# A decoder step on eight cores: attention masks added by VectorE in the pass that takes the row maximum

## The diff under test

The mask matmuls go. VectorE adds the mask to the scores in PSUM, in place, and takes the maximum of the sums in the same instruction, `tensor_tensor_reduce`: out = (in0 * 1.0) + in1, and the accumulated maximum, starting from NEG, goes to one column. A unit of A takes two such instructions, one for each component, where one `tensor_reduce` did both. The waits for the mask tables move from TensorE to VectorE, and the load of A's table waits for B's last bias rather than B's last scores.

```diff
@@ sync
                 if not ahead and n == 3 * (NG + 1) + 1:
-                    sp.wait_ge(s_s, BH)
+                    sp.wait_ge(s_bias, BH)
                     sp.dma_start(mask[:, 0:SEQ], d["c_causal"]).then_inc(s_mask, 16)
@@ tensor, kind == "score", B
-                        pe.wait_ge(s_mask, 16)
...
-                            nc.tensor.matmul(out, qz[:, g, n, :], kT[buf][:, pair, at * P:(at + w) * P],
-                                             start=True, stop=False)
-                            mm = nc.tensor.matmul(out, identb[:, :], mask[:, col:col + w * P], start=False, stop=True)
+                            mm = nc.tensor.matmul(out, qz[:, g, n, :], kT[buf][:, pair, at * P:(at + w) * P],
+                                                  start=True, stop=True)
@@ A
-                        pe.wait_ge(s_mask, 32)
...
-                                nc.tensor.matmul(out, qz[:, queries_at(NG + h // 2), 2 * (h % 2) + c, :],
-                                                 kT[buf][:, h % 2, b:b + 512], start=True, stop=False)
-                                mm = nc.tensor.matmul(out, identb[:, :], mask[:, b:b + 512], start=False, stop=True)
+                                mm = nc.tensor.matmul(out, qz[:, queries_at(NG + h // 2), 2 * (h % 2) + c, :],
+                                                      kT[buf][:, h % 2, b:b + 512], start=True, stop=True)
@@ vector, kind == "score"
-                    src = scores[:, :, :] if n >= BH else scores[:, :, :].rearrange(
-                        "p c n -> p (c n)")[:, 0:columns_of(n)]
-                    nc.vector.tensor_reduce(s[:, MAX:MAX + parts], src, AX.X, ALU.max).then_inc(s_step, 1)
-                    steps += 1
+                    dve.wait_ge(s_mask, 16 if n < BH else 32)
+                    flat = scores[:, :, :].rearrange("p c n -> p (c n)")[:, 0:columns_of(n)]
+                    for c in range(parts):
+                        src = flat if n < BH else scores[:, c, :]
+                        nc.vector.tensor_tensor_reduce(src, src, mask[:, 0:columns_of(n)], 1.0, NEG, ALU.add, ALU.max,
+                                                       s[:, MAX + c:MAX + c + 1]).then_inc(s_step, 1)
+                    steps += parts
```

## What the kernel has to compute

```python
# A, per block of 128 queries; SEQ = 1024 keys
mask = kpos[None, :] <= qpos[:, None]
sc = jnp.einsum('bqhce,bkhce->bchqk', qb, k).astype(jnp.float32) * ATTN_SCALE
p = jax.nn.softmax(jnp.where(mask, sc, -jnp.inf), axis=-1)
a = p[:, 0] - lam * p[:, 1]
return jnp.einsum('bhqk,bkhe->bqhe', a, vf)
# B, per dilated group
sc = jnp.where(mask[:, None], sc, -jnp.inf)
m = jnp.max(sc, axis=-1, keepdims=True)
p = jnp.exp(sc - m)
```

## Where the time went without the edit

| | before |
|---|---|
| median of 3 timed runs (lowest to highest) | 751.21 us (738.07 to 754.35) |
| span of the profiled execution, slowest core | 731.2 us |
| spans of the eight cores | 718.1 to 731.2 us |
| mean granted TensorE clock, eight cores | 0.980 to 0.989 |
| TensorE (PE) busy | 651.5 us, 89% |
| VectorE (DVE) busy | 273.1 us, 37% |
| ScalarE (ACT) busy | 219.7 us, 30% |
| GpSimd (POOL) busy | 84.0 us, 11% |

### One profiled run, no edit

One profiled execution on the slowest core, in us unless ns is written; L12 is line 12 of the kernel. 1 busy time (PEld: TensorE's weight loads), 2 busy tenths in 40 slices (PEclk: granted clock), 3 DMA queues, 4 the chain that ended last, 5 costly groups with the idle time before them and its releaser, 6 DMA issues. The chain is left out here.

```text
span 731.2 us, 13054 instructions; the slowest of 8 cores (718.1 to 731.2 us)
## 1 busy us (share of the span) xinstructions
PE 651.5 (89%) x5308; PEld 560.6 (77%) x5308; DVE 273.1 (37%) x767; ACT 219.7 (30%) x469; POOL 84.0 (11%) x100
## 2 busy tenths in 40 slices
PE   0389988899999999899899989897999879999995
PEld 0268866676887976797778967795877879999995
DVE  2944254464342064414433163411352443222102
ACT  3732343453232242324314242320243221000110
POOL 2440001232223112111110112000000000000000
PEclk9999998999999999999999999999899989999998
DMA  7564446777557645143314133004974758888880
GB/s 179 168 187 149 141 164 223 254 246 243 175 173 224 210 154 192 56 134 116 116 58 131 58 124 116 2 9 110 320 262 124 227 170 266 283 286 279 292 316 38
DMA packets 35020, 127.47 MB, mean 174 GB/s; under 512 B 5728, under 2 KB 9344, under 8 KB 31328
## 3 DMA queue, kind: packets, MB, share of 16 engines
q1 hardware_dynamic: 25200, 87.46, 36.5%
q0 software_dynamic: 9760, 39.16, 17.0%
HBM read 124.10 MB, written 7.96 MB: 181 GB/s over the span
## 5 line engine op out<-in xcount | busy, mean ns | idle before, releaser
L725 PE MATMUL p_z<-p_whi,h_hi 128*128 128x256 f32 x728 | 217.1, 298 | 37.9 <-DVE p_wlo L1072 16.8
L725 PE MATMUL p_z<-p_wlo,h_hi 128*128 128x256 f32 x728 | 208.4, 286 | 0.0
L725 PE MATMUL p_z<-p_whi,h_lo 128*128 128x256 f32 x728 | 207.8, 285 | 0.0
L725 PEld LDWEIGHTS p_z<-p_whi,h_hi 128*128 128x128 f32 x728 | 140.1, 192 | 60.1 <-issue 21.2
L725 PEld LDWEIGHTS p_z<-p_whi,h_lo 128*128 128x128 f32 x728 | 140.9, 194 | 0.1
L725 PEld LDWEIGHTS p_z<-p_wlo,h_hi 128*128 128x128 f32 x728 | 139.8, 192 | 0.0
L1472 PE MATMUL m_b<-m_h,ring 128*128 128x136 f32 x704 | 84.6, 284 | 3.9 <-DVE m_h L1587 3.9
L1472 PEld LDWEIGHTS m_b<-m_h,ring 128*128 128x128 f32 x704 | 84.1, 194 | 4.3 <-issue 4.0
L1072 DVE TENSOR_TENSOR p_wlo<-p_raw,p_whi 128x512 fp32r<-128x512 f32 x84 | 54.9, 689 | 43.5 <-ACT p_whi L904 41.5
L668 POOL DMA_INDIRECT p_pages<-cache_v,p_rows x32 | 30.4, 949 | 214.0 <-PE p_z L826 142.8
L904 ACT ACTIVATE p_whi<-p_raw 128x512 fp32r<-128x512 f32 x84 | 49.7, 628 | 13.3 <-PE p_z L725 8.1
(11 more groups left out here) (228 smaller groups left out, 722.5 us busy)
## 6 DMA issues: line engine op xcount, KB each, us to landing
ring<-w_own SPq DMA_DIRECT2D x94, 512.0 KB, 5.0
p_raw<-w_sections SPq DMA_DIRECT2D x25, 1024.0 KB, 5.9
old_win_sample<-state_win POOLq DMA_DIRECT2D x8, 512.0 KB, 6.5
p_prob<-xT SPq DMA_DIRECT2D x6, 516.0 KB, 5.7
b_kT<-win_kT SPq DMA_DIRECT2D x1, 1664.0 KB, 17.9
p_val<-xT SPq DMA_DIRECT2D x2, 516.0 KB, 9.7
p_raw<-win_v SPq DMA_DIRECT2D x1, 1024.0 KB, 19.3
old_win_sample<-state_win POOLq DMA_DIRECT2D x2, 496.0 KB, 5.6
```

The costliest lines, as they stand in the source:

```text
L725: mm = nc.tensor.matmul(z[:, 0:CW], a[:, k, tok], b[:, k, :], start=(k == 0 and m == 0), stop=(k == KT - 1 and m == 2))
```

## Forecast, written ahead of the run

TensorE, 89% busy, was taken to bound the kernel; 9.2 us of mask matmuls removed, about 1 us given back, so about 8 us off the middle of 738 to 754 us: 740 us predicted, 726 to 751 in 8 of 10 cases.

## Timing with the edit

New time over old: 0.9883, so faster.

| | before | changed |
|---|---|---|
| median of 6 runs each (lowest to highest) | 737.38 us (733.65 to 754.35) | 728.35 us (724.98 to 738.12) |
| ratio, 95% interval | | 0.9883 [0.9845, 0.9921] |
| span of the profiled execution | 731.2 us | 723.2 us |
| TensorE / VectorE busy | 651.5 / 273.1 us | 643.2 / 278.5 us |

The changed kernel is 1.2% faster: 737.38 x 0.0117 = 8.6 us. In some executions a die's cores are granted a lower TensorE clock (0.94 to 0.95 instead of 0.98) and the whole usually takes 10 to 20 us more, and by their times the 751.21 and 754.35 us of before are counted among these; the medians hold such runs, the ratios leave them out.

The account below looks back on a forecast made before the run.

Parts of the forecast that it names:

- 9.2 us off TensorE: Attention stretch: mask matmuls removed, 32 x 0.22 = 7.0 us in branch A, 4 x 0.55 = 2.2 us in B.
- VectorE 3.6 us more: Masked row maximum at 1.28 us per 1,024 columns: 0.4 us more per unit of A, 0.1 us per unit of B.
- The chain from scores to exponentials: Attention units: scores ready 0.9 us (A) or 0.5 us (B) earlier, so the chain gets no longer.
- at most about 1 us was to be given back: TensorE waits only 4.0 us for combined probabilities, so no more than about 1 us of the gain is lost.
- The rival: Fused instruction at half pace, 30 us more VectorE, over half seen by TensorE: about 765 us; slower given 0.07.
- the middle of that spread less 8 us: Whole kernel: times before spread from 738 to 754 us; forecast level is their middle, not the median, less 8 us.

## Review

### Why the prediction was right in direction and size, and where it missed

The main cause: TensorE sets the time in the attention stretch, and the mask matmuls held it for 9.0 us (32 slots of 0.215 us over 512 columns in branch A, 2.1 us in branch B; a slot is the distance from a matmul's start to the next one's). Removing them took 8.6 us off the kernel (737.38 us before, ratio 0.9883 [0.9845, 0.9921], median after 728.35 us). Without any mask at all the ratio was 0.9874; with the mask matmuls kept and VectorE's fused maximum added it was 0.9989. With every mask matmul issued twice the mean span of the cores grew by 8.4 +- 1.1 us. With the same number of matmuls moved behind the scores, where they delay no maximum, the gain was gone (1.4 +- 1.3 us under before).

- **The forecast took 9.2 us off TensorE.** Right: it is 9.0 us with one more digit of the slot. From the first score matmul of a unit of A to the first matmul of the values TensorE took 4.30 us before and 3.44 after, 0.86 us less. The step that counted was to take the distance between the starts, 0.22 us, as the price of a mask matmul, not its 0.38 us of duration, which runs on under the next one; by the durations these matmuls are busy for 12.1 us in branch A and 4.8 us in B, 16.9 us. In that stretch of the last unit of A the granted clock was 1.00 and the distance 0.21 to 0.22 us.
- **The forecast gave VectorE 3.6 us more, 0.4 us for a unit of A and 0.1 us for one of B.** Mis-sized: from the start of the maximum to the bias it is 0.17 us more for a unit of A and 0.07 us for one of B, 1.6 us in all. The pace was taken from another two-input pass (1.28 us over 1,024 columns, both inputs fp32 in SBUF), and 0.1 us was added for the gap. The fused pass takes 1.25 us, and the read of the first result overlaps the second pass (both start at 520.10 in the last unit of A). In a unit of A most of the surplus is that two passes over 1,024 columns take 2.50 us where one over 2,048 took 2.29.
- **The chain from scores to exponentials was to get no longer, and at most about 1 us was to be given back.** Right for the chain: from the first score matmul to the bias the last unit of A took 6.83 us before and 6.14 after. TensorE's wait for the combined probabilities is 3.9 us after and 4.0 before, and with the mask matmuls kept and only VectorE's instruction changed the time stayed (0.9989 [0.9970, 1.0007]). What is given back is not settled: the changed kernel's ratio is 0.0013, about 1 us, above the 0.9874 without any mask, within the noise, and the mean span of its cores is 1.7 +- 1.0 us above.
- **The rival: were the fused pass at half the pace, TensorE would see over half of the surplus, and the time would be about 765 us.** The pass didn't run so slowly. The share was too high besides: with the plain maximum run ahead of the fused one, 24 us more of VectorE in the same steps, 7.9 us came out (about 3 either way), a third. They came not through the weight splits, which the forecast named, but through copies of turned keys, the decode attention's steps and a gate's evacuation. The 765 us doesn't follow from its own terms either: half of 30 us on the 738 us of the forecast's sum gives 753, and 765 asks for nearly all of it.
- **The forecast was 740 us, "the middle of that spread less 8 us".** The difference of 8 us held, the level didn't. The middle of 738 and 754 less 8 is 738; the other 2 us had no reason given. The middle itself, 746 us, was 9 us above the 737.4 us that the kernel before took over six runs, and the last 1 us is the gain, 9.0 us between the two medians. The profiled span of 731.2 us, with all eight cores at 0.980 or more, was in the table and pointed to the lower level: in the changed kernel's profiled run the time was 1.8 us above the span (724.98 and 723.2 us), and the four lowest runs of the kernel before took 733.65 to 738.07 us. That 728.35 us lies in the range of 726 to 751, close to its lower end, is owed to the width of the range, three times the gain.

### What to carry to other kernels

Where an engine is busy 9 tenths of a stretch, as TensorE was here (89% of the span), work taken from it can come off the end at the price of its slots (the distance between starts), wherever in the stretch it lies: 8.6 of 9.0 us here. Work given to an engine that was busy little over a third of the time (VectorE, 38% on the page of the changed kernel on that chip) was not free here: a third of 24 us showed, by the small steps that queue behind the long one; the added 1.6 us was too little to tell from nothing. A mask that is added on the way to a row maximum can ride in the pass over PSUM that has to be made anyway: here it cost 7 ns over 1,280 columns, the read of the result (141 ns, partly under the pass), and 0.21 us where one instruction became two.

### What the runs showed of the hardware that I had not expected

- The fused add-and-maximum on PSUM, in place, with a bf16 second operand from SBUF, took 1,499 ns over 1,280 columns, the plain maximum 1,492 ns. The read of its result is an instruction of its own, 141 ns, and starts under the end of the pass (the pass starts at 518.95 and lasts 1.23 us, the read starts at 520.10, and so does the next pass).
- A bf16 matmul between fp32 ones carries no cost of changing over that these traces show: the first of two in a row holds TensorE for 0.21 us, the second for 0.22 us.
- A small setup instruction of VectorE (128 by 32, tile `p_aT`) took 0.61 us on most cores and 3.95 us on one of eight in the kernel before, on two of eight in the changed one. Why stays open; it makes the busy time of a single core a poor measure of a change of 2 us.
